# A two-layer decoder trunk: the second tile's first norm moved to another stage, the gates computed by tanh, and items of neighbouring stages interleaved

## The edit

- **Tile 1's first norm.** Its x comes in once more for the squares, three chunks of 128 channels in flight, into rows of `hT`, while tile 0's last down runs. The squares of 8 chunks x 3 groups are summed on VectorE, and one matmul per group (`statx`) takes the place of eight. The rows stay in `xcs`. The `apply` steps come in the second group of tile 0's last `ple`, from the x that is loaded into `R` as before.
- **Gates.** `sigmoid(z)` becomes `0.5 * (1 + tanh(z / 2))`: ScalarE computes the tanh, VectorE adds the 1 in the product and the 0.5 in the addition to x.
- **Order in tile 1.** The first four up items of group 0 go among the last group's wo items, and those of layer 1 also among the last group's `ple` items of layer 0, one after every second item, from the second on. In tile 0 the order is unchanged (the first guest comes at item 9 of 8).
- **Roots after down.** The last group's `rstd` stands right behind its last down item in the list; its `stat` follows two items later. The lags of the statistics in `ple` shrink near the end of a group.

```diff
+MIX_WO = ((9, 1), (2, 2))
+MIX_DOWN = ((9, 1), (9, 1))
+MIX_PLE = ((9, 1), (2, 2))
+DLAG = (2, 2)
...
+        def root_first(t, n, g):
+            ringS.take((6, 7), (t, n, g), ("ln", t, n, g))
+            scale(t, n, g)
...
+            if kind == "ple" and g == len(GROUPS[t]) - 1 and n < 8:
+                sum_lag = min(3, 8 - d)
...
+                if (t, l, w) == (0, L - 1, 1):
+                    for c in range(8):
+                        add("xpre", c)
+                    jobs.extend([[], []] + [[("sqx", c)] for c in range(8)] + [[("statx", 0), ("statx", 1)], [("statx", 2)]])
...
+            def after_down():
+                root_first(t, n + 1, last)
+                if (t, l, w) == (0, L - 1, 1):
+                    assert not jobs
+                    for c in range(8):
+                        add("xstage", c)
...
-                    if t == 0:
-                        for c in range(8):
-                            add("xstage", c)
-                        jobs += [[], [], first_norm("sq0", 1, 0, 0)]
-                        jobs += [first_norm("stat0", 1, 0, c - 1) + first_norm("sq0", 1, 0, c) for c in range(1, 8)]
-                        jobs += [first_norm("stat0", 1, 0, 7) + [("rstd0", 1, 0)]]
...
+                    if (t, l, g) == (0, L - 1, 1):
+                        applies.extend((1, 0, gg, c) for gg in range(3) for c in range(8))
...
+        def mixed(main, guest, first, every):
+            out, guest = [], list(guest)
+            for i, x in enumerate(main):
+                out.append(x)
+                if guest and i + 1 >= first and (i + 1 - first) % every == 0:
+                    out.append(guest.pop(0))
+            return out + guest
...
+            order += mixed(outs_by_group[-1], head[0], *MIX_WO[t])
+            order += several(head[1:]) + body + several(tail[:-1])
+            items = ple(t, l)
+            order += mixed(tail[-1], items[0], *MIX_DOWN[t]) + several(items[1:-1])
+            after = ffns[stages[i + 1] + (0,)][0][0] if i + 1 < len(stages) else []
+            order += mixed(items[-1], after, *MIX_PLE[t])
...
+                    e.matmul(take_stat(1, 0, g)[:, :n], ones_bf[:], hT[:, 6, cs], start=True, stop=True).then_inc(*tick("statx", g))
...
-                    e.activation(out=tmpA_for("gsig", *k)[:, :n], in_=src[:, :n], func=AF.Sigmoid).then_inc(*tick("gsig", *k))
+                    e.activation(out=tmpA_for("gtanh", *k)[:, :n], in_=src[:, :n], func=AF.Tanh, scale=0.5).then_inc(*tick("gtanh", *k))
...
-                        e.tensor_tensor(out=acc[:, :n], in0=ta[:, :n], in1=y[:, :n], op=ALU.mult).then_inc(*tick("mgm", *k))
+                        e.scalar_tensor_tensor(out=acc[:, :n], in0=ta[:, :n], scalar=1.0, in1=y[:, :n], op0=ALU.add, op1=ALU.mult).then_inc(*tick("mgm", *k))
```

More of the change, by code:

```diff
@@ L2 @@
 from contextlib import ExitStack
+from functools import partial
 import concourse.bass as bass
@@ L34 @@
 BRANCH_ROW = (0, 8, 12)
-RSTDX_ENDS = [(4, 8), (8, 9)]
 GROUPS = [[(0, 512), (512, 512)], [(0, 384), (384, 384), (768, 320)]]
@@ L221, in item @@
             rate = APPLIES.get(step[0], 0)
-            if step[0] == "ple" and applies and step[1] == 1 and applies[0][1] % 2:
-                rate = 1
+            if step[0] == "ple" and applies and applies[0][0] == 1:
+                rate = 2 if applies[0][3] == 0 else 1
             if step[0] == "up" and not applies:
@@ L239, in stat @@
                 add("sq", *squares.pop(0)[1])
-            if (t, n, g) not in stat_at:
-                ringS.take((6,) if (t, n) == (0, 8) else (6, 7), (t, n, g), ("ln", t, n, g))
+            if (t, n, g) not in stat_at and (n % 2 == 0 or d == 7):
+                ringS.take((6, 7), (t, n, g), ("ln", t, n, g))
             add("stat", t, n, d, g)
-            if d == 7:
+            if d == 7 and (t, n, g) not in rstd_at:
                 scale(t, n, g)
+        def root_first(t, n, g):
+            ringS.take((6, 7), (t, n, g), ("ln", t, n, g))
+            scale(t, n, g)
         def scale(t, n, g):
@@ L263, in need @@
                 apply(applies)
-            assert (t, n, g) in rstd_at
+            assert (t, n, g) in rstd_at or (t, n) == (1, 0)
         def after_x(kind, t, n, d, g):
@@ L268, in after_x @@
             if kind == "down" and g == len(GROUPS[t]) - 1:
-                sum_lag = 2
+                sum_lag = DLAG[t]
+            if kind == "ple" and g == len(GROUPS[t]) - 1 and n < 8:
+                sum_lag = min(3, 8 - d)
             sums.append((age[0] + sum_lag, (t, n, d, g)))
@@ L290, in run_job @@
                 if k[2] == 0:
-                    ringS.take((7,) if k[0] else (6, 7), (k[0], 0, k[1]), ("ln", k[0], 0, k[1]))
+                    ringS.take((6, 7), (0, 0, k[1]), ("ln", 0, 0, k[1]))
                 add("sq0", *k)
@@ L294, in run_job @@
                 scale(k[0], 0, k[1])
+            elif what == "statx":
+                ringS.take((6, 7), (1, 0) + k, ("ln", 1, 0) + k)
+                add("statx", *k)
+                add("rstd", 1, 0, *k)
             elif what == "biases":
@@ L300, in run_job @@
             else:
+                if what == "sqx" and k[0]:
+                    for g in range(3):
+                        ringX.take(range(3), ("sqx", k[0], g), ("sqxadd", k[0], g))
                 add(what, *k)
@@ L325, in schedule, with ffn, up, before_down @@
         jobs += [[]] * 12 + [[("setup_mask",)], [], [], [("biases",)]]
[L327 to L353, removed]
+        def ffn(t, l, w):
+            n, last = 4 * l + 2 * w, len(GROUPS[t]) - 1
+            def up(f, g):
+                k = (t, l, w, f, g)
+                bank(("up_g",) + k, ("silu",) + k)
+                bank(("up_u",) + k, ("act",) + k)
+                ringA.take(range(NTA), ("silu",) + k, ("act",) + k)
+                need(t, n, g)
+                if (t, w, f, g) == (1, 0, 11, 0):
+                    assert not jobs and not late
+                    add("state_in", l)
+                item("up", *k)
+                if g == last:
+                    free_slab(("up", t, l, w, f), ("up_u", t, l, w, f, g))
+            def before_down():
@@ L354, in ffn @@
                 if w == 0:
                     add("pload", t, l)
[L357 to L378, removed]
+                if (t, l, w) == (0, L - 1, 1):
+                    for c in range(8):
+                        add("xpre", c)
+                    jobs.extend([[], []] + [[("sqx", c)] for c in range(8)] + [[("statx", 0), ("statx", 1)], [("statx", 2)]])
+            def down(d, g):
+                k = (t, l, w, d, g)
+                bank(("down",) + k, ("res",) + k)
+                item("down", *k)
+                after_x("down", t, n + 1, d, g)
+                if g == last:
+                    free_slab(("down", t, l, w, d), ("down", t, l, w, d, g))
@@ new lines, in after_down @@
+            def after_down():
[4 more added lines that the diff above has]
+                        add("xstage", c)
+            grp = range(last + 1)
+            head = [[partial(up, f, g) for f in range(HEAD)] for g in grp]
+            body = [partial(up, f, g) for f in range(HEAD, NF) for g in grp] + [before_down]
+            body += [partial(down, d, g) for d in range(8 - TAIL) for g in grp]
@@ L379, in mixer, with pc, branches @@
+            tail = [[partial(down, d, g) for d in range(8 - TAIL, 8)] for g in grp]
+            tail[last].append(after_down)
+            return head, body, tail
+        def mixer(t, l):
+            ng = len(GROUPS[t])
+            grp = range(ng)
+            pcs_due = []
+            def pc():
+                k = pcs_due.pop(0)
+                bank(("pc",) + k, ("pcs",) + k)
+                add("pc", *k)
+            def branches():
                 for g in grp:
@@ L445, in mixer @@
                             k = (t, l, d, g, br)
-                            bank(("gate",) + k, ("gsig",) + k)
+                            bank(("gate",) + k, ("gtanh",) + k)
                             bank(("ybr",) + k, ("mgm",) + k)
-                            ringA.take(range(NTA), ("gsig",) + k, ("mgm" if br == BRANCHES[0] else "mg",) + k)
+                            ringA.take(range(NTA), ("gtanh",) + k, ("mgm" if br == BRANCHES[0] else "mg",) + k)
                             item("merge", *k)
@@ L454, in mixer @@
                         add("conv_out" if d == 1 else "pool_out", l)
[L455 to L464, removed]
-                    need(t, 4 * l + 3, g)
[L466 to L484, removed]
-                    if t == 0:
-                        for c in range(8):
-                            add("xstage", c)
-                        jobs += [[], [], first_norm("sq0", 1, 0, 0)]
-                        jobs += [first_norm("stat0", 1, 0, c - 1) + first_norm("sq0", 1, 0, c) for c in range(1, 8)]
-                        jobs += [first_norm("stat0", 1, 0, 7) + [("rstd0", 1, 0)]]
[L491 to L495, removed]
+            def wo(d, g):
```

(125 more changed lines are left out.)

5 lines of the change are left out of this document (1 added, 4 removed).

## What the kernel has to compute

```python
def trunk_layer(x, p, conv_buf, pool_buf, start, w):
    h = rmsnorm(x, w['g_ffn1'])
    x = x + 0.5 * swiglu(h, w['w_ffn1_up'], w['w_ffn1_down'])
    h = rmsnorm(x, w['g_mix'])
    z = h @ w['w_in']
    u_a, v_a, b_gate, c_gate, x_b, x_c, gates = jnp.split(z, SPLITS, axis=-1)
    ...   # three branches, y_a, y_b and y_c, each (tokens x 1024)
    g = jax.nn.sigmoid(gates).reshape(n, t, N_BRANCH, D_MODEL)
    merged = g[:, :, 0] * y_a + g[:, :, 1] * y_b + g[:, :, 2] * y_c
    x = x + merged @ w['w_o']
    h = rmsnorm(x, w['g_ffn2'])
    x = x + 0.5 * swiglu(h, w['w_ffn2_up'], w['w_ffn2_down'])
    h = rmsnorm(x, w['g_ple'])
    x = x + jax.nn.sigmoid(h @ w['w_ple_gate']) * (p @ w['w_ple_proj'])
    return x, v_a, new_conv, new_pool
```

## The kernel as it stood

| | before |
|---|---|
| median of three runs | 3529.86 us (3162.9 to 3747.59) |
| profiled execution | 3161.37 us |
| its span, slowest core | 3159.8 us (cores 3153.0 to 3159.8) |
| granted TensorE clock, mean of the cores | 0.995 to 0.997 |
| TensorE busy | 3082.6 us (98%) |
| VectorE, ScalarE, GpSimd busy | 1280.5 (41%), 926.8 (29%), 464.6 us (15%) |

### Profiler output for the unedited kernel

The page is one execution under the profiler, slowest core; times in us unless marked ns, Lnnn a source line. Parts: engine busy times, 40 slices in busy tenths (PEclk is TensorE's granted clock), DMA queues, the critical chain, the costliest instruction groups (busy, mean ns, idle before and its releaser), DMA issues.

```text
span 3159.8 us, 49134 instructions; the slowest of 8 cores (3153.0 to 3159.8 us)
## 1 busy us (share of the span) xinstructions
PE 3082.6 (98%) x17008; PEld 1672.4 (53%) x17151; DVE 1280.5 (41%) x2350; ACT 926.8 (29%) x1736; POOL 464.6 (15%) x906
## 2 busy tenths in 40 slices
PE   7999999999999999999999999999999999999997
PEld 2444444444444444444566556666656665666664
DVE  2225644226214644214522664522362257553226
ACT  3114323115112523113511342311151135232115
POOL 2111111111111111111111111111111111111110
PEclk9999999999999999999999999999999999999999
DMA  9455456544454545546574443544335434445431
GB/s 176 72 82 73 61 77 91 78 70 74 76 77 75 81 61 87 81 71 116 127 142 73 77 74 61 88 74 68 62 59 86 74 62 73 68 71 85 67 64 57
DMA packets 143116, 252.18 MB, mean 80 GB/s; under 512 B 19104, under 2 KB 33696, under 8 KB 142880
## 3 DMA queue, kind: packets, MB, share of 16 engines
q0 software_dynamic: 125392, 222.68, 46.0%
q1 hardware_dynamic: 17488, 26.35, 2.8%
HBM read 461.50 MB, written 10.10 MB: 149 GB/s over the span
## 4 chain that ended last, share of the span: by engine, by line
PE 91%; DVE 3%; ACT 2%; issue 2%; DMA 1%; DVEq 0%; POOL 0%; ACTq 0%; SPq 0%; POOLq 0%
PE bank L624 89%; DVE sb_hT L941 1%; PE bank L668 1%; DMA sb_xT<-xT 1%; DVE sb_tmpB L1125 1%; ACT L882 0%; DMA sb_unit<-w_ffn_up 0%; DVE sb_xT L941 0%; ACT L803 0%; DVE sb_xT L1127 0%; PE bank L711 0%; ACT sb_rstd L807 0%; PE bank L721 0%; DVE sb_tmpB L1021 0%; DVE sb_tmpB L1016 0%
## 5 line engine op out<-in xcount | busy, mean ns | idle before, releaser
L624 PE MATMUL bank<-sb_hT,sb_unit 128*128 128x512 bf16 (+2 forms) x11110 | 2073.0, 343 | 16.0 <-DVE sb_hT L941 6.4
L624 PEld LDWEIGHTS bank<-sb_hT,sb_unit 128*128 128x128 bf16 x11200 | 1094.7, 98 | 923.1 <-issue 37.5
L624 PE MATMUL bank<-sb_R,sb_unit 128*128 128x512 bf16 (+2 forms) x5078 | 964.1, 341 | 2.2
L624 PEld LDWEIGHTS bank<-sb_R,sb_unit 128*128 128x128 bf16 x5120 | 499.9, 98 | 412.4 <-issue 0.7
L955 DVE TENSOR_TENSOR sb_R<-sb_tmpA,bank 128x512 bf16<-128x512 f32 (+2 forms) x440 | 261.2, 594 | 952.2 <-PE bank L624 910.7
L813 ACT ACTIVATE sb_tmpA<-bank 128x512 f32<-128x512 f32 (+2 forms) x440 | 229.8, 522 | 964.1 <-PE bank L624 949.7
L1159 POOL DMA_DIRECT2D sb_unit<-w_ffn_up x352 | 186.8, 546 | 1023.5 <-PE bank L624 1000.5
L878 ACT ACTIVATE sb_tmpA<-bank 128x512 f32<-128x512 f32 (+2 forms) x240 | 125.3, 522 | 381.1 <-PE bank L624 337.2
L962 DVE SCALAR_TENSOR_TENSOR sb_xT<-bank,sb_xT 128x320 f32<-128x320 f32 (+2 forms) x160 | 95.5, 597 | 295.1 <-PE bank L624 295.1
L941 DVE SCALAR_TENSOR_TENSOR sb_hT<-sb_xT,sb_vec_sb,sb_rstd 128x512 bf16<-128x512 f32 (+2 forms) x296 | 177.6, 657 | 77.8 <-ACT sb_rstd L809 77.8
L797 ACT ACTIVATE sb_tmpA<-sb_xT 128x384 f32<-128x384 f32 (+2 forms) x140 | 77.5, 553 | 439.5 <-DVE sb_xT L962 439.5
(11 more groups left out here) (127 smaller groups left out, 1188.3 us busy)
## 6 DMA issues: line engine op xcount, KB each, us to landing
sb_unit<-w_ffn_up POOLq DMA_DIRECT2D x352, 256.0 KB, 6.2
sb_unit<-w_in POOLq DMA_DIRECT2D x176, 256.0 KB, 6.8
sb_unit<-w_ffn_down POOLq DMA_DIRECT2D x128, 256.0 KB, 5.0
sb_unit<-w_ffn_down POOLq DMA_DIRECT2D x64, 192.0 KB, 4.2
sb_unit<-w_o POOLq DMA_DIRECT2D x32, 256.0 KB, 9.4
sb_unit<-w_ple_gate POOLq DMA_DIRECT2D x32, 256.0 KB, 6.0
sb_R<-xT SPq DMA_DIRECT2D x8, 544.0 KB, 18.0
sb_xT<-xT SPq DMA_DIRECT2D x8, 544.0 KB, 23.1
```

The source lines that it names most:

```text
L624: last = e.matmul(out, lt, rh, start=(i == 0), stop=(i == len(pairs) - 1))
```

## Expected

TensorE was taken to bound the kernel; 4 us of tile-border gaps, 3.5 of matmuls and 4 of interleaving summed to about 12 us off 3162.9, giving 3151 us, in a range of 3135 to 3167.

## Timing with the edit

New time over old: 0.9928, so faster.

Four runs took 3138.26 to 3140.52 us (median 3138.85). In some runs the cores of one die (half of the chip's eight) or of both were granted a lower TensorE clock and took longer; all ratios and times from here on leave those runs out. Beside the runs of the kernel before on the same chip the ratio is 0.9928 (interval 0.9916 to 0.9940): about 23 us faster. The forecast was 12 us faster. The time lies within the stated range; the gain is nearly twice the forecast.

What follows compares the result with a forecast made beforehand.

Steps and rivals of the forecast that it cites:

- 4 of gaps: Border of the tiles: of 5.7 us idle above the floor, 4 come back as squares, tables and roots move under the downs.
- 3.5 for 21 matmuls: Tile 1's first norm: 24 matmuls become 3, and 21 fewer give 3.5 us of TensorE's own time.
- 4 for interleaved items in tile 1: Tile 1, 2030 to 2400 and partly again in layer 1: interleaved items fill about 4 us of TensorE's gaps.
- The floor: TensorE in a stretch of only up items: idle 0.9 of 190 us, about 0.5%, which the change can't touch.
- The tanh's work on ScalarE lies off the path: Gates on ScalarE: the tanh's work was taken to be off the path, with no term in the sum.
- The danger that was named: Three interleaved stretches: if tanh and silu sit in different tables, loads of 1.28 us total 30 us, ending near 3185 us.
- The last embedding stage keeps its order: Last embedding stage with the norm behind it: order kept, so its idle time, within the last 70 us's 20.6, was excluded.

## Review

### Why the forecast had the direction right and the size wrong

About 23 us were gained (ratio 0.9928) where 12 were forecast, and the main cause is the moved first norm of tile 1. With that norm alone put back under tile 0's last embedding stage, the kernel took 0.9967 of the time before, so the move is worth 0.4%, some 12 us. The gates by tanh together with the interleaved items are worth nearly all the rest: with both undone the ratio was 0.9962, a loss of 10.0 us on one core (core 7, to which the figures below refer unless they say otherwise).

Place by place the forecast missed elsewhere. Its sum had 7.5 us at the border of the tiles (4 of gaps, 3.5 for 21 matmuls), 4 for interleaved items in tile 1, and nothing for the rest. Between marks in the traces the gains are 8.2 us at the border of the tiles, 9.8 in tile 1 up to layer 1's second up (2.7, 4.2 and 2.9 at its three borders), 3.4 from there to the end, and 1.2 at tile 0's border of layers.

- **The step that failed most is the 4 us for tile 1, where 9.8 were gained.** Interleaving alone, undone, cost 5.8 there (1.2, 3.4 and 1.2). The root moved right behind the last down had no term for tile 1; with the root late again 3.4 us were lost at the three borders (1.3, 0.8 and 1.3).
- **Gaps were counted as idle time alone.** In the kernel before, a wait of 2.96 us behind a square was followed by eight matmuls in 3.31 us in place of 1.89, at half clock (lines below). The granted clock of 0.98 over 80 us and 0.97 over 50 us stood in the rows the forecast used, worth 3.1 us (80 x 0.02 + 50 x 0.03), and was left out of the sum. On each of the eight cores the clock fell three or four times between 60 and 3110 us, worth 5 to 7 us; after the change it didn't fall there once.
- **The floor was no idle time.** The forecast took 0.9 us idle in 190 us of up items for a floor that the change can't touch. Its row has 864 matmuls for 880 weight loads: records are missing. The same stretch of the kernel after, with 881 matmuls, is busy for 190.00 us. All gaps that were read off busy sums carry this error; TensorE's waits were 35.7 us before, from 60 us on, and 24.7 after.
- **At the border of the tiles the size was nearly right, 7.5 against 8.2 us, but as a sum of other terms.** The moved norm, put back alone, cost 11.4 us: 4.7 of waits, 3.2 of clock and 3.5 of matmuls (9.6 to 12.9 over the eight cores, by how often the clock fell). The early root, expected to help there, took back 1.4.
- **"The tanh's work on ScalarE lies off the path" was another wrong step.** With sigmoid gates in the new order the kernel lost 9.3 us (3147.17 us, ratio 0.9958). ScalarE is 29% busy, but runs in order: a table load of 1.28 us ahead of a square delays the statistic that TensorE waits for (1.86 us at the border of tile 1's layers), and there the clock fell after it on five of the eight cores. The page "ScalarE activation tables: per-element evaluation and per-set limits" of the Trainium skill, section "What a function is on this engine", says that two functions in different sets are one load (1283 ns) apart and two in one set need no switch; the trace agrees, with loads of 1283 ns between sigmoid and silu and none between tanh and silu.
- **The danger that was named had its sign turned.** The forecast feared a load at each change between tanh and silu, 30 us in all. Those loads belong to sigmoid: with it, interleaving lost 1.6 us at the border of tile 1's layers (6.1 us against 4.5 without interleaving; 1.0 in the mean of the eight cores), and with tanh it won 3.4. Even the right danger was far smaller than 30 us, as only one of the three stretches interleaves gates with silu: sigmoid had six loads more there, 7.7 us of ScalarE, and none more at the two borders where up items go among those of wo.
- **The shorter lags of the statistics were left out** and are worth 3.5 us at tile 0's border of layers, in the presence of tanh. The early root came to 0.5 us over the whole kernel: it won in tile 1 and lost in tile 0.
- **"The last embedding stage keeps its order" overlooked 3.4 us.** Its items keep their order, but its gates and its root changed. No single undoing lost more than 0.6 there. Before, ScalarE loaded three tables within 8 us at the stage's start (gate, root, gate). The clock fell there on three of the eight cores, which lose 3.4 us by the marks; the other five lose 2.5 to 2.8, so the clock isn't the main part. Whether late root and sigmoid together cost the rest was not tried, so this part stays open.

The wait at the border of the tiles in the kernel before (core 6), with eight matmuls behind it, at half clock, and eight of the same shape 4 us later, at full:

```profile
1492.01 0.48 PE L650 MATMUL bank<-sb_R,sb_ones_bf 128*128 128x384 bf16 x1 [2.96 <-ACT sb_R L778]
1492.34 3.31 PE L624 MATMUL bank<-sb_hT,sb_unit 128*128 128x512 bf16 x8
...
1496.31 1.89 PE L624 MATMUL bank<-sb_hT,sb_unit 128*128 128x512 bf16 x8
```

The parts overlap and don't add up one by one. At tile 0's border of layers the kernel with sigmoid alone lost 2.7 us, the one with the old lag and the late root 1.3, and the kernel before, with all three, 1.2. In each of them the clock falls once there, 1.7 us, and in the kernel after not at all, so each undoing is charged with the same fall.

### What to carry to other kernels

When the bottleneck engine waits, read the granted clock of the stretch beside the idle time: behind some waits of 2 to 3 us TensorE ran 3.4 us at half clock, which cost 1.7 us more. Before calling a small gap idle, compare the matmul records with the weight loads of the same stretch. Look for the engine that is hardly busy but serves in order: table loads of ScalarE just ahead of a small result that gates the next stage are on the path at 29% load. And before interleaving two stages, see that their functions share a table; at one border the same interleaving won 3.4 us or lost 1.6 by that alone. Last, compare a forecast place by place: one border came out nearly right here by terms that the sum didn't have.

### What the runs showed of the hardware

- With the old lag the clock fell at tile 0's border of layers (789.5 us) after five waits of TensorE from 786 us on, four of 0.29 us and one of 0.88. Elsewhere waits of 0.98, 1.40 and 2.28 us passed without a fall, and a wait of 2.09 us in the kernel before was followed by one on core 6 (1519 us) and not on core 7 (1518 us). The length of the longest wait alone does not tell.
- A table load starts 0.02 us after the activation before it and the next activation follows some 0.01 us behind it (an activation's end at 2326.31, load at 2326.33 for 1.28 us, next at 2327.63). The Trainium skill, page "ScalarE: Activation LUTs", section "What ACT_TABLE_LOAD costs", gives 1283 ns and a drain of some 1380 ns more for each switch; the load agrees, the drain is not seen here.
- Eight loads of tile 1's x, 544 KB each, landed in a median of 7.1 us when three were in flight, and in 18.8 us when all eight were sent at once, later and beside other transfers (core 6).
